# State-space stage of a hybrid decoder block reordered, gated unit with two buffers and its weights loaded earlier

## The edit

In stage m, `u_proj` and `u_out` are split: chunks 0 to 2 of the next block, then `y_all(ct)` on PE (`y_out(ct)` on ScalarE), then chunk 3. The modulation row moves: `mod(ct)` now runs right after `u_proj(ct)`, for ct = 0 ahead of the loop, so row 8 + ct is multiplied one block earlier; its `mod_row` stands ahead of `lag0(ct)`, and its store and the next bias are issued a block earlier as well. `products`, `sums`, `scan`, `tables` and `lags` stay as they are.

The gated unit's weights move from `hT` to `wbig` and are loaded at the end of POOL's list of stage m, once the last modulation row has read `wbig`. Column block 3 of `w_out` is now the one that sits in `wbig`: three blocks are loaded in stage g, the fourth at the start of stage o ahead of the two `f_load`s. In stage g there are four PSUM banks, two buffers `gte` and two `osm`; ScalarE's square and scaling of tile jt (`kept`) come after the two sigmoids of tile jt + 1. The semaphores of `wo` and of the f stage's `wd` slots are made one family (`late_w`).

```diff
@@ m_sp
+            mod_store(sp, 8)
+            mod_bias(sp, 10)
             for ct in range(8):
...
                 if ct < 7:
                     t_in(ct + 1)
-                mod_store(sp, 8 + ct)
-                if ct < 6:
-                    mod_bias(sp, 10 + ct)
+                    mod_store(sp, 9 + ct)
+                if ct < 5:
+                    mod_bias(sp, 11 + ct)
@@ m_gps, at its end
+            pool.wait_ge(g_mm, 16)
+            pool.dma_start(out=wgl, in_=w_glu.rearrange("(kt p) n -> p kt n", p=128)).then_inc(s_wgl, 16)
@@ m_act
             for ct in range(8):
                 if ct < 7:
-                    u_out(ct + 1)
+                    u_out(ct + 1, range(3))
                 y_out(ct)
+                if ct < 7:
+                    u_out(ct + 1, range(3, 4))
@@ m_vec
+            mod_row(dve, 8, 0)
             lag0(0)
             for ct in range(8):
                 scan(ct)
...
+                    mod_row(dve, 9 + ct, 0)
                     lag0(ct + 1)
-                mod_row(dve, 8 + ct, 0)
@@ m_pe
                     if ct > 0 and tc == 0:
-                        pe.wait_ge(g_ev, 8 + ct - 1)
+                        pe.wait_ge(g_ev, 8 + ct)
...
+            def mod(ct):
+                pe.wait_ge(m_uT, 2 * (4 * ct + 3))
+                mod_products(pe, 8 + ct, 0)
+            u_proj(0, range(4))
+            mod(0)
             g_turn(0)
             lags(0)
             for ct in range(8):
                 v_in(ct)
                 if ct < 7:
-                    u_proj(ct + 1)
-                    pe.wait_ge(m_uT, 2 * (4 * (ct + 1) + 3))
-                else:
-                    pe.wait_ge(g_ev, 15)
-                mod_products(pe, 8 + ct, 0)
+                    u_proj(ct + 1, range(3))
                 y_all(ct)
                 if ct < 7:
+                    u_proj(ct + 1, range(3, 4))
+                    mod(ct + 1)
                     g_turn(ct + 1)
                     lags(ct + 1)
@@ stage g
-        wgl = hview[:, 8192:16384]...
+        wgl = wbig[:]...
-            g_wgl(pool)
-            for dc in range(4):
-                pool.dma_start(out=wo[dc][:], ...).then_inc(o_wo, 16)
+            for dc in range(3):
+                pool.dma_start(out=wo[dc][:], ...).then_inc(late_w[dc], 16)
@@ g_act
+            def kept(jt):
+                act.wait_ge(s_osm, 4 * jt + 4)
+                if jt > 0:
+                    act.wait_ge(s_sqsum, jt)
+                act.activation(out=ysel, in_=osm[jt % 2], func=AF.Square).then_inc(s_sq, 1)
+                act.activation(out=yT[:, jt, :], in_=osm[jt % 2], func=AF.Identity, scale=gsl[:, jt:jt + 1]).then_inc(s_yT, 1)
             for jt in range(8):
                 for hc in range(2):
                     n = 2 * jt + hc
                     act.wait_ge(s_glu, n + 1)
-                    if n > 0:
-                        act.wait_ge(s_osm, 2 * n)
-                    act.activation(out=gte, in_=ps[hc], func=AF.Sigmoid, ...
+                    if n >= 2:
+                        act.wait_ge(s_osm, 2 * n - 2)
+                    act.activation(out=gte[hc], in_=ps[n % 4], func=AF.Sigmoid, ...
                 if jt > 0:
+                    kept(jt - 1)
+            kept(7)
@@ g_pe
-                    if n >= 2:
-                        pe.wait_ge(s_gte, n - 1)
+                    if n >= 4:
+                        pe.wait_ge(s_gte, n - 3)
@@ o_gps
+            pool.dma_start(out=wo[3][:], in_=wov[:, :, 1536:2048]).then_inc(late_w[3], 16)
             for w in range(2):
                 f_load(pool, w)
@@ o_pe
-                    pe.wait_ge(o_wo, 16 * (dc + 1))
+                    pe.wait_ge(late_w[dc], 16)
```

More of the change, by code:

```diff
@@ L876, in m_act, with u_out @@
                 act.activation(out=t, in_=t, func=AF.Exp).then_inc(m_sin, 1)
-            def u_out(ct):
+            def u_out(ct, tcs):
                 if ct > 0:
                     act.wait_ge(m_uw, 16 * ct)
-                for tc in range(4):
+                for tc in tcs:
                     act.wait_ge(m_proj, 4 * ct + tc + 1)
@@ L922, in y_out @@
                 act.activation(out=vgsh[:].rearrange("p g x -> p (g x)"), in_=psall[:, 3072:4096], func=AF.Gelu).then_inc(m_gelu, 1)
-            u_out(0)
+            u_out(0, range(4))
             turned(0)
@@ L1110, in m_vec, with u_proj @@
                         sums(ct + 1, part)
+                    mod_row(dve, 9 + ct, 0)
                     lag0(ct + 1)
-                mod_row(dve, 8 + ct, 0)
         def m_pe(pe):
-            def u_proj(ct):
+            def u_proj(ct, tcs):
                 pe.wait_ge(m_wu[ct % 2], 16 * (ct // 2 + 1))
-                for tc in range(4):
+                for tc in tcs:
                     if 4 * ct + tc >= 2:
@@ L1203, in build @@
         vgT = hview[:, 0:8192].rearrange("p (k t) -> p k t", k=8)
-        wgl = hview[:, 8192:16384].rearrange("p (k n) -> p k n", k=8)
-        ysel, osm = (hview[:, 16384 + 2048 * i:18432 + 2048 * i].bitcast(F32) for i in range(2))
-        gte = hview[:, 20480:21504].bitcast(F32)
+        wgl = wbig[:].rearrange("p a b -> p (a b)").rearrange("p (k n) -> p k n", k=8)
+        ysel = hview[:, 16384:18432].bitcast(F32)
+        osm = [hview[:, 18432 + 2048 * i:20480 + 2048 * i].bitcast(F32) for i in range(2)]
+        gte = [hview[:, 22528 + 1024 * i:23552 + 1024 * i].bitcast(F32) for i in range(2)]
         def g_sp(sp):
@@ L1211, in g_sp @@
                 sp.dma_start(out=vgT[:, ct, :], in_=vgd[ct].rearrange("g c s x -> (g c) (s x)")).then_inc(m_vr, 16)
[L1213 to L1214 removed]
         def g_gps(pool):
[L1217 to L1219 removed]
+            for dc in range(3):
+                pool.dma_start(out=wo[dc][:], in_=wov[:, :, dc * 512:(dc + 1) * 512]).then_inc(late_w[dc], 16)
             for jt in range(8):
@@ L1232, in g_act @@
                     act.wait_ge(s_glu, n + 1)
-                    if n > 0:
-                        act.wait_ge(s_osm, 2 * n)
-                    act.activation(out=gte, in_=ps[hc], func=AF.Sigmoid, bias=bgl[:, jt:jt + 1]).then_inc(s_gte, 1)
-                act.wait_ge(s_osm, 4 * jt + 4)
+                    if n >= 2:
+                        act.wait_ge(s_osm, 2 * n - 2)
+                    act.activation(out=gte[hc], in_=ps[n % 4], func=AF.Sigmoid, bias=bgl[:, jt:jt + 1]).then_inc(s_gte, 1)
                 if jt > 0:
-                    act.wait_ge(s_sqsum, jt)
-                act.activation(out=ysel, in_=osm, func=AF.Square).then_inc(s_sq, 1)
-                act.activation(out=yT[:, jt, :], in_=osm, func=AF.Identity, scale=gsl[:, jt:jt + 1]).then_inc(s_yT, 1)
+                    kept(jt - 1)
+            kept(7)
         def g_vec(dve):
@@ L1247, in g_vec @@
                     dve.wait_ge(s_gte, 2 * jt + hc + 1)
-                    if jt > 0:
-                        dve.wait_ge(s_yT, jt)
-                        dve.wait_ge(s_sq, jt)
+                    if jt >= 2:
+                        dve.wait_ge(s_yT, jt - 1)
+                        dve.wait_ge(s_sq, jt - 1)
                     for h in range(2):
-                        dve.tensor_tensor(out=osm.rearrange("p (r n q m) -> p q r n m", r=4, n=2, q=4)[:, 2 * h + hc],
+                        dve.tensor_tensor(out=osm[jt % 2].rearrange("p (r n q m) -> p q r n m", r=4, n=2, q=4)[:, 2 * h + hc],
                                           in0=vgT[:, jt, sl].rearrange("p (r h n m) -> p h r n m", r=4, h=2, n=2)[:, h],
-                                          in1=gte.rearrange("p (r h n m) -> p h r n m", r=4, h=2, n=2)[:, h], op=ALU.mult).then_inc(s_osm, 1)
+                                          in1=gte[hc].rearrange("p (r h n m) -> p h r n m", r=4, h=2, n=2)[:, h], op=ALU.mult).then_inc(s_osm, 1)
         def g_pe(pe):
@@ L1262, in g_pe @@
                     n = 2 * jt + hc
-                    if n >= 2:
-                        pe.wait_ge(s_gte, n - 1)
+                    if n >= 4:
+                        pe.wait_ge(s_gte, n - 3)
                     for ct in range(8):
-                        mm = pe.matmul(ps[hc], lhsT=wgl[:, ct, jt * 128:(jt + 1) * 128], rhs=vgT[:, ct, hc * 512:(hc + 1) * 512],
+                        mm = pe.matmul(ps[n % 4], lhsT=wgl[:, ct, jt * 128:(jt + 1) * 128], rhs=vgT[:, ct, hc * 512:(hc + 1) * 512],
                                        start=(ct == 0), stop=(ct == 7))
@@ L1275, in build @@
         with ExitStack() as ph:
-            wo = [wbig] + [sb("wo%d" % i, [128, KT, 512], BF16, ph) for i in range(1, 4)]
+            wo = [sb("wo%d" % i, [128, KT, 512], BF16, ph) for i in range(3)] + [wbig]
             gt1, sh2, G2 = (sb(n, [128, D], F32, ph) for n in ("gt1", "sh2", "G2"))
@@ L1306, in build @@
             "one", "ssq", "ms", "root", "rsq", "S", "A", "tA", "tB", "gt", "add"))
-        o_wo, o_mod, n_spill, n_g2 = sem("o_wo"), sem("o_mod"), sem("n_spill"), sem("n_g2")
+        o_mod, n_spill, n_g2 = sem("o_mod"), sem("n_spill"), sem("n_g2")
+        WD = 9
```

(1 more changed line is left out.)

7 lines of the change are left out of this document (2 added, 5 removed).

## The computation

```python
u, q, k, v = split(h @ w_in)                  # u: 1024 wide, the state-space half
# s5 mixer: 64 groups of 16 channels, 64 complex states a group
bu = einsum('bsgc,gpc->bsgp', u, bb)          # inputs to the states
st = associative_scan(st * abar + bu)         # over positions
y  = real(einsum('bsgp,gcp->bsgc', st, c)) + d_skip * u
vg = gelu(y)
out = vg * sigmoid(vg @ w_glu + b_glu)        # the gated unit
y = concat([rmsnorm(out), rmsnorm(y_att)])
x = x + gt1 * (y @ w_out)                     # gt1, sh2, sc2, gt2: rows of silu(c) @ w_mod + b_mod
x = x + gt2 * ((silu(h2 @ w_gate) * (h2 @ w_up)) @ w_down)
```

## Baseline

| What | Value |
|---|---|
| Time of the runs, us | median 2577.18 of 2577.18, 2565.38, 2734.74 |
| The profiled execution, us | 2563.12, span of its slowest core 2561.5 |
| PE busy in the span | 1835.1 us, 72% |
| DVE busy | 866.8 us, 34% |
| ACT busy | 602.2 us, 24% |
| POOL busy | 531.3 us, 21% |
| DMA | 230.67 MB, mean 90 GB/s |

### Profiler output for the unedited kernel

The page is one execution under the profiler, slowest core; times in us unless marked ns, Lnnn a source line. Parts: engine busy times, 40 slices in busy tenths (PEclk is TensorE's granted clock), DMA queues, the critical chain, the costliest instruction groups (busy, mean ns, idle before and its releaser), DMA issues.

```text
span 2561.5 us, 27921 instructions; the slowest of 8 cores (2537.2 to 2561.5 us)
## 1 busy us (share of the span) xinstructions
PE 1835.1 (72%) x10000; PEld 876.1 (34%) x10000; DVE 866.8 (34%) x1307; ACT 602.2 (24%) x1003; POOL 531.3 (21%) x487
## 2 busy tenths in 40 slices
PE   2221158778878743545543688899999999999998
PEld 0111123444434421222221243344444444344433
DVE  0034455656046636566562266110011001000013
ACT  0023322555235522222221333100000000000012
POOL 0000001222022213453451343100001000104430
PEclk8655579888989876767766899899999999999989
DMA  9932153312067472465556992946546544375535
GB/s 157 163 90 99 66 82 56 41 18 26 9 103 112 71 97 35 84 106 83 86 97 112 188 204 83 140 66 89 76 66 85 80 66 107 87 111 92 82 58 132
DMA packets 291799, 230.67 MB, mean 90 GB/s; under 512 B 90544, under 2 KB 273328, under 8 KB 287184
## 3 DMA queue, kind: packets, MB, share of 16 engines
q0 software_dynamic: 226544, 146.81, 41.7%
q1 hardware_dynamic: 65120, 82.08, 12.1%
HBM read 345.61 MB, written 23.10 MB: 144 GB/s over the span
## 4 chain that ended last, share of the span: by engine, by line
PE 52%; DVE 14%; DMA 9%; issue 8%; ACT 7%; POOL 6%; SPq 2%; DVEq 0%; POOLq 0%; ACTq 0%
PE ps L1628 24%; PE ps L1632 11%; DMA wm<-w_mod 5%; PE ps L1124 4%; POOL mul L854 4%; PE ps L629 3%; PE ps L1467 2%; DVE ps L587 2%; POOL spare L421 2%; DVE ps L588 2%; PE ps L639 2%; PE ps L173 1%; DVE yT L271 1%; DVE hb L275 1%; DVE CAst L1042 1%
## 5 line engine op out<-in xcount | busy, mean ns | idle before, releaser
L1628 PE MATMUL ps<-yT,hT 128*128 128x512 bf16 x2816 | 610.5, 380 | 1.5 <-ACTq L141 1.5
L1628 PEld LDWEIGHTS ps<-yT,hT 128*128 128x128 bf16 x2816 | 276.1, 98 | 335.7 <-issue 5.2
L1632 PE MATMUL ps<-yT,actT 128*128 128x512 bf16 x1248 | 279.6, 386 | 11.5 <-DMA yT<-w_down 11.5
L1581 DVE TENSOR_TENSOR actT<-ps,sg 128x512 bf16<-128x512 f32 x88 | 60.9, 692 | 554.1 <-PE ps L1628 554.1
L639 PE MATMUL ps<-hT,wkq 128*128 128x512 bf16 x768 | 184.5, 397 | 11.5 <-DVE spare L562 7.1
L1559 ACT ACTIVATE sg<-ps 128x512 f32<-128x512 f32 x88 | 52.5, 597 | 547.7 <-PE ps L1628 547.7
L1632 PEld LDWEIGHTS ps<-yT,actT 128*128 128x128 bf16 x1248 | 123.1, 99 | 165.8 <-issue 23.1
L1124 PE MATMUL ps<-hT,wu 128*128 128x512 bf16 x512 | 119.7, 397 | 40.8 <-ACT uT L885 29.2
L421 POOL TENSOR_TENSOR spare<-spare,sinT 128x512 f32<-128x512 f32 x48 | 60.8, 1267 | 377.9 <-ACT spare L460 377.9
L629 PE MATMUL ps<-wbig,hT 128*128 128x512 bf16 x512 | 114.7, 387 | 30.0 <-DMA wbig<-w_in 26.2
L295 PE MATMUL ps<-consts,hb 128*128 128x128 bf16 x256 | 29.8, 308 | 146.7 <-DVE hb L275 146.7
(11 more groups left out here) (281 smaller groups left out, 2476.3 us busy)
## 6 DMA issues: line engine op xcount, KB each, us to landing
wbig<-w_mod POOLq DMA_DIRECT2D x20, 2048.0 KB, 19.0
hT<-w_gate POOLq DMA_DIRECT2D x22, 1024.0 KB, 9.4
hT<-w_up POOLq DMA_DIRECT2D x22, 1024.0 KB, 13.5
yT<-w_down POOLq DMA_DIRECT2D x39, 512.0 KB, 11.0
xt<-xb SPq DMA_DIRECT2D x16, 1024.0 KB, 4.8
wm<-w_mod POOLq DMA_DIRECT2D x4, 2048.0 KB, 27.2
wkq<-w_in POOLq DMA_DIRECT2D x16, 512.0 KB, 7.7
hT<-xb SPq DMA_DIRECT2D x32, 256.0 KB, 7.5
```

The source lines that it names most:

```text
L1581: dve.tensor_tensor(out=actT[:, f, hc * 512:(hc + 1) * 512], in0=ps[4 + n % 4], in1=sg[n % 2][:], op=ALU.mult).then_inc(f_act, 1)
L1628: mm = pe.matmul(ps[bank], lhsT=wt[:, kt, f2 * 128:(f2 + 1) * 128], rhs=h2T[:, kt, tsl], start=(kt == 0), stop=(kt == KT - 1))
L1632: return pe.matmul(ps[tt], lhsT=actT[:, 4 * fb + fi, tt * 128:(tt + 1) * 128], rhs=wdslot(11 * dc + fb)[:, fi, :], start=(fb == 0 and fi = ...
```

## A guess before measuring

No engine fills stages m and g, so the wait closing each ring was taken to bound them. Terms -91 - 7.5 - 15.5 + 17 = -97 on 2563 gave 2466, plus 4 for the median: 2470 us, range 2440 to 2525.

## On the chip

The edit saved 3.3% of the run time.

| Kernel | Time | Ratio to the kernel before, 95% interval |
|---|---|---|
| before | 2570.87 us, median of 3 runs (2565.38 to 2577.18) | |
| changed | 2487.16 us, median of 4 runs (2482.55 to 2490.2) | 0.9672 [0.9638, 0.9706] |

In some executions of any of these kernels the cores of one die run at a lower granted clock and take some per cent longer (2734.74 us in a fourth run of the kernel before), and these are left out of all medians and ratios here.

A forecast was written before the change was run, and what follows sets the result against it.

The forecast's parts named there:

- What bounds stage m: Stage m: 17.7 us of PE work on u and the modulation row lie in series with POOL and DVE each step.
- The step of 35.1 us: Stage m, v_in to v_in: 35.1 us a step against 48.1, saving 91 us over 7 steps.
- three instructions at 0.72 to 0.75, the last beside POOL again: Part 3 of sums in a stage m step: its instructions were to end at t = 30.1 us.
- (b): Stage m, reload of Ush: lands at 27 to 35 us, wanted at 33.2; long landings add up to 2 us.
- (c): Stage m, load of T01: may land late beside the modulation load, y_all at 12 or 13 us instead of 11.
- a rival in which every step is 39.1: Stage m: T01 lands late and the Ush ring takes over; 63 us saved, 2494 us, chance 0.15.
- (d): Stage m, modulation weights on in-order PE: landing 19.2 us after issue, say 25 at worst, nothing lost.
- the slower rival: Stage m: modulation weights become the ring; landing up to 31.5 us is free, at 55 it is 2630 us; chance 0.03.
- Start of stage g: Wait before PE's first matmul of stage g: vgT follows w_glu as the limit, -7.5 us, bounds -3.5 and -15.
- Gated unit: Stage g: 3.7 us a tile set by the single ysel, 38.5 us against 54.3, -15.5, bounds -13 and -19.
- Stage o: Start of stage o: PE waits at n = 3 for late w_out block 3, +17 us, bounds 0 and +27.
- Exclusion of DVE and POOL: Stage m rival: the two engines shut each other out altogether, 43 us a step, -36, 2521 us; chance 0.07.

The follow-up runs named there:

- e7: The changed kernel with the u projection of the next block left whole ahead of y_all, the modulation row still moved: 2489.87 us, 0.9695 of the kernel before.
- e5: The changed kernel with the 16 matmuls of each modulation row of stage m run twice: span 2488.3 us in one run.
- e8: The changed kernel, but POOL starts the next block's products only when DVE has finished this block's sums: 2491.57 us, 0.9688 of the kernel before.
- e4: The changed kernel with w_glu loaded early into hT and all four w_out blocks issued in stage g: 2469.26 us, 0.9606 of the kernel before.
- e10: The changed kernel with w_glu early into hT, four w_out blocks in stage g, whole u projection, POOL held for DVE's sums: 2459.99 us, 0.9567 of before.
- e2: The changed kernel with w_glu back in its old place, loaded at stage g's start with all four w_out blocks: 2482.18 us, 0.9665 of the kernel before.

## Looking back

### Why the prediction was right, and where it was off

**What bounds stage m** held: the modulation row in series with POOL was the term. Its removal alone (e7) gives the full 36.5 us step, and PE is off the ring (e5).

**The step of 35.1 us** was 36.5, the largest error of the sum, 7.4 us over seven steps. Written from the end of v_in, core 0 has the first `sums` at 13.5 us, part 2 at 20.2, part 3 at 26.4 (forecast 13.3, 20.2, 26.4); the end of part 3 is at 31.6 against 30.1. The bullet "three instructions at 0.72 to 0.75, the last beside POOL again" had the ratio turned round: three of the four were slow, 3 x 0.75 us more instead of 0.75. POOL's first product started 0.9 us after the second instruction had begun, which was slowed all the same; why is open. The last step, after which POOL has no further block to begin, is 34.2: 2.3 us shorter, the three extensions. e8 removes them and finds 34.9, the rest being the 0.6 us by which `scan` is now stretched.

**(b) and (c), Ush and T01,** were called covered "unless landings are at the long end", and then 2 us, with a rival in which every step is 39.1. Neither was the form it took: most steps are untouched and single ones are 43 and 48 us. (b) and (c) were priced one by one; the trace shows them in one chain with SP's queue, where `vgd`, `t_in` and the reload stand in order, so a delay of one is carried to the next and then meets the following modulation load. This cost core 4, the slowest, 11.7 us of its span of 2486.7. The median of the cores does not show it.

**(d), the modulation weights,** landed in 15.4 to 25.7 us on core 4 and in up to 27.0 on core 3, a little over the 25 taken as the worst. PE never waited for them ahead of v_in; the slower rival did not come near its 31.5 us.

**Start of stage g:** -5.2 for -7.5, inside its bounds. PE waits for vgT, as forecast (DMA hT<-vgd, 27.5 us on core 4), which meets the blocks of `w_out`.

**Gated unit:** -15.3 for -15.5; the ring of `ysel` holds (3.7 us from one POOL sum to the next).

**Stage o:** +17.1 for +17, landing 38.8 us for 37.4; that the late block is the term is shown by e4. The weighing came out on the side of the row: a transfer from POOL's queue beside a busy SP queue took 35.6 to 39.5 us. The estimate of 6.8 us from the formula of the Trainium skill (DMA: Bandwidth & Descriptors, section "Anatomy of one DMA — SWDGE (gpsimd) path") did not hold for it. That SP's queue is what slows it is argued from the shares of the two queues and not tested by a run of its own.

**Exclusion of DVE and POOL** did not come as priced: the ordinary step is 36.5 us and not 43, and the single step of 43.1 on core 3 has the other cause. By the Trainium skill (SBUF — State Buffer, section "Who interferes with whom") a DVE instruction with at most one SBUF input, outside the two-port modes, does not contend with GpSimd; the rows of lines 1076 to 1079 in e8 agree (0.68 us beside POOL). By its exclusive lock for two SBUF inputs a pair was estimated at 1.82 us; the pairs here still step at 1.55.

**The time:** 84 us, from 2570.87 to 2487.16, against the 97 of the prediction's sum. Of the difference 7.4 went to stage m's steps and 2.3 to the start of stage g. The stretch ahead of the first v_in, put at nothing, is 1012.7 us in place of 1010.4; in e10, which begins stage m in the same order, the part of it from the first u projection to v_in is as long as before (80.5 us for 80.3), so nothing shows that the change lengthens it. The forecast also starts from the profiled execution, 2563, and adds 4 for the distance to the median, which is 8 by the runs here. In the profiled execution after the change, whose time is 2488.3, the forecast sum of 2466 with the 7.4, the 2.3 and the 11.7 of core 4's long step comes to 2487; the single spans also differ from core to core by other things (2453.6 to 2486.7), so this is a reckoning and not a proof. The terms of the gated unit and of stage o came true one by one, each with its mechanism; the slowed third part of `sums` and the long steps of single cores are what the sum had not foreseen.

### What to carry to other kernels

When a wait stands at the head of an engine's queue only to reuse a buffer for unrelated work, move that work a step earlier: here it was worth 84 us, and the reordering around it nothing. Price the transfers of one queue as one chain, not one by one: a short delay ahead of an in-order queue can grow to a whole transfer on a single core, and here a store of u put off by some 2 us was enough. And follow a buffer that an edit fills to the one it displaces: loading `w_glu` ahead into `wbig` gained 5 us and cost 17 in the next stage, while its old place was free at the same moment.

### What the runs showed of the hardware

- The barrier with a drain on POOL did not open until the loads that POOL had issued had landed, although nobody in that stage waits for them: 10.69 us of waiting in e2 (landed 1375.4, next instruction 1376.26), 2.45 us in e4 (1365.0, 1365.83), and 0.8 to 0.9 us from landing to next instruction on all 8 cores of both. A prefetch across such a barrier must fit into the stage in which it is issued.
- Issuing eight stores from SP took 3.7 us with POOL's queue quiet and 9.5 us on core 4, 11.9 us on core 3, with a 2 MB load from POOL's queue in flight.
- A DVE instruction with two SBUF inputs was slowed from 0.72 to 1.46 us though POOL's first product is recorded to start 0.9 us after it. Between them POOL was issuing a DMA (line 167); whether that or the recorded start explains it is open.
